# Sample index products of four samples side by side in 32-column strips, with seven gather buffers

### What does this kernel compute?

```python
def index_scores(q_idx, w_idx, k_idx):
    dots = jnp.einsum('bqhd,bkd->bqhk', q_idx, k_idx).astype(jnp.float32)
    return jnp.einsum('bqhk,bqh->bqk', jax.nn.relu(dots), w_idx.astype(jnp.float32)) * IDX_SCALE

def dsa_sample(q, kv_new, q_idx, w_idx, k_idx_new, cache_kv, cache_idx, page_table, rel_bias):
    b, t = q.shape[:2]
    past = page_table.shape[1] * PAGE_SIZE
    ...
    kidx_past = cache_idx[page_table].reshape(b, past, IDX_DIM)
    kidx_all = jnp.concatenate([kidx_past, k_idx_new], axis=1)
    q_pos = past + jnp.arange(t)
    sc = jnp.where(jnp.arange(n_keys)[None, None, :] <= q_pos[None, :, None],
                   index_scores(q_idx, w_idx, kidx_all), -jnp.inf)
    _, sel = lax.top_k(sc, n_sel)
```

### What was edited?

The products write 32 PSUM partitions each: four samples (0, 2, 4, 6, then 1, 3, 5, 7) go to four column strips of the array, and two samples share a strip and add up there. They are issued in two sets of eight products, behind the transposes of the fifth and of the eighth sample. Both halves of a sample are turned into one PSUM slot of 1024 columns and copied by one instruction, back into the buffer that was gathered into. There are seven such buffers; two gathers start at once, five more when VectorE has read the index queries of the samples, and the eighth when the sixth sample is turned. VectorE computes the row numbers, `w1` and the new token's products earlier. Eight of its top-k rounds move from beside the index products into the attention, where `ROUND_AT` has 18 entries, not 10. The copies of the attention's outputs move from VectorE to ScalarE.

```diff
-        A_IP = nA; nA += 16
+        A_IP = nA; nA += NB
...
-        ip = r1[:, 3848:5896].rearrange("p (s n) -> p s n", s=2)
-        kiT = r1[:, 0:1024].rearrange("p (s n) -> p s n", s=2)
+        idx_flat = qiz[:].rearrange("p a t -> p (a t)")
+        idx_slots = [r1[:, 3848:4872], r1[:, 4872:5896]] + [idx_flat[:, x * 1024:(x + 1) * 1024] for x in range(4)] + [r1[:, 0:1024]]
+        IDX_ORDER = (0, 2, 4, 6, 1, 3, 5, 7)
+        IDX_SETS = {4: range(0, 4), 7: range(4, 8)}
...
@@ TensorE
-            pe.wait_ge(new_ready, 2)
+            pe.wait_ge(new_ready, 1)
...
-            def idx_product(n):
-                b, g = divmod(n, 2)
-                pe.wait_ge(a_free, A_IP + n + 1)
-                return pe.matmul(sv(V_IS)[:, g, :], w1[:, b * 128:(b + 1) * 128], kiT[:, n % 2, :], start=(b == 0), stop=(b == 7),
-                                 skip_group_check=True)
-
-            for x in range(17):
-                if x < 16:
-                    b, g = divmod(x, 2)
-                    pe.wait_ge(pages_in[b % 2], 16 * (b // 2 + 1))
-                    pe.wait_ge(a_free, A_IP + x - 1)
-                    for y in range(4):
-                        c = g * 512 + y * 128
-                        mm = pe.transpose(sa(A_IP + x)[:, 0, y * 128:(y + 1) * 128], ip[:, b % 2, c:c + 128], ident)
-                    mm.then_inc(a_full, 1)
-                if x == 1:
-                    pe.wait_ge(v_free, V_IS - 1)
-                if x >= 1:
-                    mm = idx_product(x - 1)
+            def idx_products(at):
+
+                pe.wait_ge(a_free, A_IP + max(at) + 1)
+                for g in range(2):
+                    for x in at:
+                        b = IDX_ORDER[x]
+                        r = slice(32 * (b // 2), 32 * (b // 2) + 32)
+                        mm = pe.matmul(sv(V_IS)[r, g, :], w1[:, b * 128:(b + 1) * 128][:, r], idx_slots[x % 7][:, g * 512:(g + 1) * 512],
+                                       start=(b % 2 == 0), stop=(b % 2 == 1), skip_group_check=True)
+                return mm
+
+            pe.wait_ge(v_free, V_IS - 1)
+            for x in range(NB):
+                pe.wait_ge(pages_in[x % 7], 16 * (x // 7 + 1))
+                pe.wait_ge(a_free, A_IP + x - 1)
+                out = sa(A_IP + x).rearrange("p b n -> p (b n)")
+                for y in range(8):
+                    mm = pe.transpose(out[:, y * 128:(y + 1) * 128], idx_slots[x % 7][:, y * 128:(y + 1) * 128], ident)
+                mm.then_inc(a_full, 1)
+                if x in IDX_SETS:
+                    mm = idx_products(IDX_SETS[x])
             mm.then_inc(v_full, 1)
...
@@ ScalarE
-            for n in range(16):
-                act.wait_ge(a_full, A_IP + n + 1)
-                A(kiT[:, n % 2, :], sa(A_IP + n)[:, 0, :], ACT.Identity).then_inc(a_free, 1)
+            for x in range(NB):
+                act.wait_ge(a_full, A_IP + x + 1)
+                A(idx_slots[x % 7], sa(A_IP + x).rearrange("p b n -> p (b n)"), ACT.Identity).then_inc(a_free, 1)
...
+                if u >= 13 and u % 8 == 5 and u < NA:
+                    copy_group(act, u // 8 - 1)
...
+        def copy_group(act, x):
+            act.wait_ge(pv_done, 8 * x + 8)
+            nc.scalar.activation(oS[x % 2], psV[:, x % 2, 1, :], ACT.Identity).then_inc(o_copied, 1)
...
@@ VectorE
-            ROUND_AT = list(range(1, 20, 2))
+            ROUND_AT = list(range(1, 30, 2)) + [41, 44, 47]
...
-            for _ in range(8):
+            link(v.memset(w1, 0.0))
+            w1v = w1.rearrange("p (b x) -> p b x", x=144)
+            ...
+            v.tensor_tensor(irel[:, 0:64].rearrange("p (h b) -> p h b", h=H), qiz[:, :, SEQ:T],
+                            kidxT[:, SEQ:T].unsqueeze(1).broadcast_to([128, H, NB]), ALU.mult).then_inc(new_ready, 1)
+            for _ in range(6):
                 next(rounds)
...
-            for _ in range(15):
+            for _ in range(17):
                 next(rounds)
...
-            for _ in range(16):
+            for _ in range(8):
                 next(rounds)
             v.wait_ge(v_full, V_IS + 1)
...
-            def copy_group(x):
-
-                v.wait_ge(pv_done, 8 * x + 8)
-                v.tensor_copy(oS[x % 2], psV[:, x % 2, 1, :]).then_inc(o_copied, 1)
...
-                if u >= 13 and u % 8 == 5:
-                    copy_group(u // 8 - 1)
...
@@ GpSimd
-            for b in range(NB):
-                if b >= 2:
-                    g.wait_ge(a_full, A_IP + 2 * b - 2)
-                fetch(ip[:, b % 2, :], "cache_idx", IDX, b, pages_in[b % 2])
+            for x in range(NB):
+                if x == 2:
+                    g.wait_ge(queries_ready, 4)
+                    g.wait_ge(new_ready, 1)
+                if x == 7:
+                    g.wait_ge(a_full, A_IP + 6)
+                fetch(idx_slots[x % 7], "cache_idx", IDX, IDX_ORDER[x], pages_in[x % 7])
```

More of the change, by code:

```diff
@@ L428, in build @@
         mask_ready, top_done = sem("mask_ready"), sem("top_done")
-        pages_in = [sem(f"pages_in{x}") for x in range(2)]
-        IDX_IN = 16 * NB // 2
-        kv_rows = [sem(f"kv_rows{x}") for x in range(3)]
+        pages_in = [sem(f"pages_in{x}") for x in range(7)]
+        IDX_IN = (32, 16)
         lat_turned, lat_high, lat_split, kx_full, kx_squared, kx_dotted, page_sums, ss_ready = (sem(x) for x in (
@@ L870, in pe_program @@
             pe.wait_ge(a_free, n - 1)
-            pe.wait_ge(queries_ready, 1)
+            pe.wait_ge(queries_ready, 5)
             for h in range(H):
@@ L971, in value_pair @@
                 mm.then_inc(pv_done, 2)
-            pe.wait_ge(a_free, A_IP + 16)
+            pe.wait_ge(a_free, A_IP + NB)
             for p in range(-1, NP + 1):
@@ L1006, in latent_turn @@
             if j == 0:
-                pe.wait_ge(pages_in[b % 2], IDX_IN + 16 * (b // 2 + 1))
+                pe.wait_ge(pages_in[b % 2], IDX_IN[b % 2] + 16 * (b // 2 + 1))
             if p >= 2:
@@ L1119, in k_turn @@
                 n = A_KD + b * 4 + c4
-                pe.wait_ge(kv_rows[b % 3], 16 * (b // 3 + 1))
+                pe.wait_ge(pages_in[2 + b % 3], 16 + 16 * (b // 3 + 1))
                 pe.wait_ge(a_free, n - 1)
@@ L1556, in act_program @@
             latent_high(act, 0)
+            copy_group(act, 7)
             act_decode(act)
             act_tail(act)
+        def copy_group(act, x):
+            act.wait_ge(pv_done, 8 * x + 8)
+            nc.scalar.activation(oS[x % 2], psV[:, x % 2, 1, :], ACT.Identity).then_inc(o_copied, 1)
         def square_mix(act, x):
@@ L1924, in dve_program @@
             v.wait_ge(tab_loaded, 160)
+            v.tensor_scalar(rows_of[:], ptab[:], 8.0, sel[:, 80:81], ALU.mult, ALU.add).then_inc(rows_ready, 1)
             link(v.tensor_tensor(cosg, cosg, grow.unsqueeze(1).broadcast_to([128, 5, ROPE]), ALU.mult))
@@ L2005, in dve_program @@
             rounds = top_rounds()
-            ROUND_AT = list(range(1, 20, 2))
+            ROUND_AT = list(range(1, 30, 2)) + [41, 44, 47]
             v.wait_ge(v_full, V_BIAS + 1)
             v.tensor_scalar(g8, sv(V_BIAS)[0:8, 0, 0:384], -1.0, None, ALU.mult).then_inc(v_free, 1)
-            for _ in range(8):
+            link(v.memset(w1, 0.0))
+            w1v = w1.rearrange("p (b x) -> p b x", x=144)
+            for p0, c in ((0, 0), (64, 8)):
+                for odd in range(2):
+                    v.tensor_copy(w1v[p0:p0 + 64, :, c + odd:c + 8:2],
+                                  qiz[odd * 64:odd * 64 + 64, odd:8:2, SEQ:T].rearrange("p h b -> p b h")).then_inc(queries_ready, 1)
+            v.tensor_tensor(irel[:, 0:64].rearrange("p (h b) -> p h b", h=H), qiz[:, :, SEQ:T],
+                            kidxT[:, SEQ:T].unsqueeze(1).broadcast_to([128, H, NB]), ALU.mult).then_inc(new_ready, 1)
+            for _ in range(6):
                 next(rounds)
@@ L2023, in dve_program @@
             ins.then_inc(qrope_done, 1)
-            v.wait_ge(tab_loaded, 160)
-            v.tensor_scalar(rows_of[:], ptab[:], 8.0, sel[:, 80:81], ALU.mult, ALU.add).then_inc(rows_ready, 1)
-            link(v.memset(w1, 0.0))
             v.wait_ge(norm_done, len(normed))
             v.tensor_scalar(qcat[0:64, :, SEQ:T], qcat[0:64, :, SEQ:T], gT[0:64, G_KN:G_KN + 1], None, ALU.mult).then_inc(queries_ready, 1)
[L2029 to L2033, removed]
             v.tensor_copy(qd[:].rearrange("p (b h) -> p b h", b=NB), qz[:, :, SEQ:T].rearrange("p h b -> p b h")).then_inc(queries_ready, 1)
-            for _ in range(15):
+            for _ in range(17):
                 next(rounds)
@@ L2045, in dve_program @@
             v.tensor_scalar(wz[:], sel[:, 0:64], small[:, 8:9], None, ALU.mult).then_inc(new_ready, 1)
-            v.tensor_tensor(irel[:, 0:64].rearrange("p (h b) -> p h b", h=H), qiz[:, :, SEQ:T],
-                            kidxT[:, SEQ:T].unsqueeze(1).broadcast_to([128, H, NB]), ALU.mult).then_inc(new_ready, 1)
             v.wait_ge(v_full, V_WC + 2)
@@ L2190, in dve_program @@
```

(11 more changed lines are left out.)

### What does the profiler show before the change?

One profiled execution on the slowest core, in us unless ns is written; L12 is line 12 of the kernel. 1 busy time (PEld: TensorE's weight loads), 2 busy tenths in 40 slices (PEclk: granted clock), 3 DMA queues, 4 the chain that ended last, 5 costly groups with the idle time before them and its releaser, 6 DMA issues.

```text
span 1161.8 us, 22104 instructions
## 1 busy us (share of the span) xinstructions
PE 1125.1 (97%) x9038; PEld 983.1 (85%) x9038; DVE 686.5 (59%) x1541; ACT 398.9 (34%) x758; POOL 101.6 (9%) x155
## 2 busy tenths in 40 slices
PE   7999999898998999999999999899999999999998
PEld 5898886465575899999989777589999999999998
DVE  4545844979787587778886634545454545453440
ACT  4522323622577755555555424521011101000000
POOL 3100002001106300000000111100000000000000
PEclk9999999978999999999999999999999999999999
DMA  9997651022011202222213377513333333252341
GB/s 322 270 279 183 197 147 55 1 73 82 28 32 52 82 2 82 83 83 83 83 32 114 138 254 254 212 44 91 90 90 91 92 92 93 73 141 76 100 121 28
DMA packets 141874, 129.15 MB, mean 111 GB/s; under 512 B 17635, under 2 KB 135824, under 8 KB 139712
## 3 DMA queue, kind: packets, MB, share of 16 engines
q1 hardware_dynamic: 137184, 86.78, 25.4%
q0 software_dynamic: 4608, 41.23, 9.7%
HBM read 124.58 MB, written 3.41 MB: 110 GB/s over the span
## 4 chain that ended last, share of the span: by engine, by line
PE 85%; DVE 7%; ACT 3%; issue 2%; DMA 2%; POOL 0%; ACTq 0%; DVEq 0%; POOLq 0%
PE psV L1290 22%; PE psV L1033 15%; PE psA L1290 11%; PE psA L673 9%; PE psV L1158 4%; PE psV L946 3%; PE psA L1013 2%; PE psV L705 2%; PE psV L804 2%; PE psA L1083 2%; PE psV L969 1%; PE psA L955 1%; DMA r<-cache_idx,rows_of 1%; PE psV L714 1%; PE psA L1123 1%
## 5 line engine op out<-in xcount | busy, mean ns | idle before, releaser
L1033 PE MATMUL psV<-r_r,wide_r 128*128 128x260 f32 x1536 | 207.7, 288 | 2.8 <-DVE msk L2243 2.2
L1033 PEld LDWEIGHTS psV<-r_r,wide_r 128*128 128x128 f32 x1536 | 190.4, 189 | 5.3 <-issue 3.5
L1586 ACT ACTIVATE wring<-psV 128x512 f32<-128x512 f32 x128 | 76.3, 597 | 92.9 <-PE psV L1033 70.5
L1290 PE MATMUL psV<-qiz_r,wring_r 128*128 128x260 f32 x528 | 93.9, 283 | 0.0
L2444 DVE TENSOR_TENSOR wide<-wide,psV 128x520 f32<-128x520 f32 x22 | 15.3, 697 | 126.6 <-PE psV L1290 126.6
L2244 DVE TENSOR_REDUCE msk<-wring 128x8 f32<-128x512 f32 x128 | 86.4, 676 | 0.0
L1290 PEld LDWEIGHTS psV<-qiz_r,wring_r 128*128 128x128 f32 x528 | 76.2, 188 | 0.0
L673 PE MATMUL psA<-wide_r,wring_r 128*128 128x260 f32 x416 | 76.0, 285 | 0.0
L1290 PE MATMUL psA<-qiz_r,wring_r 128*128 128x260 f32 x352 | 70.9, 283 | 0.0
L1290 PE MATMUL psA<-qiz_r,r_r 128*128 128x260 f32 x352 | 70.9, 282 | 0.0
L1290 PE MATMUL psA<-hT_r,r_r 128*128 128x260 f32 x352 | 70.8, 283 | 0.0
(11 more groups left out here) (568 smaller groups left out, 2504.9 us busy)
## 6 DMA issues: line engine op xcount, KB each, us to landing
wring<-w_ffn_in SPq DMA_DIRECT2D x44, 512.0 KB, 3.7
wide<-w_ada SPq DMA_DIRECT2D x11, 1024.0 KB, 7.4
wring<-w_ffn_out SPq DMA_DIRECT2D x16, 704.0 KB, 4.6
tok<-w_ada SPq DMA_DIRECT2D x9, 1024.0 KB, 5.4
wring<-w_in SPq DMA_DIRECT2D x24, 256.0 KB, 5.9
wring<-w_out SPq DMA_DIRECT2D x8, 512.0 KB, 5.8
wide<-w_out SPq DMA_DIRECT2D x2, 2048.0 KB, 7.9
r<-w_ada SPq DMA_DIRECT2D x3, 1024.0 KB, 10.7
```

Source lines behind the costliest of these rows:

```text
L1033: mm = pe.matmul(kx[m % 2][:, hf, :], w, wtab[:, b % 2, l, 2 * k + hf, :], start=(k == 0 and w is high and l == 0), stop=(k == 1 and w is ...
L1290: mm = pe.matmul(out[:, hf, 0:HT], w[:, k, :], x[:, hf * HT:(hf + 1) * HT], start=(k0 + k == 0 and x is xh and w is high), stop=(k0 + k == ...
L1586: A(sq2[m % 2].rearrange("p (x n) -> p x n", x=2), kx[m % 2][:, :, 0:256], ACT.Square).then_inc(kx_squared, 1)
```

### What were the times without the change?

| | before |
|---|---|
| time, median of 3 runs | 1165.07 us (1163.37 to 1166.27) |
| the profiled execution, its own time | 1163.57 us |
| its span in the trace | 1161.8 us |
| TensorE (matmul) busy | 1125.1 us, 97% |
| VectorE busy | 686.5 us, 59% |
| ScalarE busy | 398.9 us, 34% |
| GpSimd busy | 101.6 us, 9% |
| chain that ended last | PE 85%, DVE 7%, ACT 3%, issue 2%, DMA 2% |

### What was expected?

The prediction took TensorE to bound the sample index stage. Saving 9.5 us there and some 0.5 from an earlier new-token product, less a net loss of 5 on VectorE, gave a net gain of 5: 1160 us, range 1155 to 1167.

### What happened to the run time?

The kernel now needs 0.67% more time.

The kernel after takes 1175.12 us (median of 18 runs, 1171.11 to 1179.31), the kernel before beside it 1167.39 us (18 runs): a ratio of 1.0067, 95% interval 1.0049 to 1.0086. It is slower, by about 8 us. The profiled execution took 1173.57 us with a span of 1171.8 (before: 1163.57 and 1161.8).

The account below looks back on a forecast made before the run.

Parts of the forecast that it names:

- Its account of the stage: Sample index stage, first transpose to max with 0: about 18 us instead of 27.9, saving 9.5.
- the price of the eight top-k rounds in the attention: Prompt attention: eight rounds of about 1.5 us move in; five cost 4 us in the first stretch, three 2 more later.
- the net loss of 5: Prompt attention: what VectorE pays back, 4 us in the first stretch, 2 in the second, less 1 from copies leaving.
- The new token's product would come 0.5 us earlier: Ahead of the sample index stage: an earlier new-token product saves some 0.5 us more.
- 4 and 1: Prompt attention losses: 4 us in the first stretch; in the second, 2 more with 1 given back by later copies.
- The rival: Index stage: strips don't overlap, stage about 27 us, loss of 5 stays, kernel 1169 us; no chance of its own given.

### Why was the prediction wrong?

The prediction was 1160 us, 5 us faster; measured was a kernel 0.67% slower (1175.12 against 1167.39 us). Its account of the stage held in the main, with 7.6 us saved. The step that failed is the price of the eight top-k rounds in the attention, and with it the net loss of 5: in the traces the attention took 13.0 us longer, and 7.2 of the 8.0 us of error are in its second half. Two terms that it put at nothing, TensorE's clock and the gathers that now start early, belong to the miss.

The main cause, outright: eight rounds, 12 us of VectorE's work, used to run beside index products that TensorE needed 28 us for. The strips make TensorE's part short, but VectorE's work stays, and neither in the attention nor beside the shorter products was there room for it. With those eight rounds left out, so that part of the top-k is missing, and everything else as in the kernel after, the kernel took 1161.87 us, a ratio to before of 0.997 (0.9946 to 0.9993) instead of 1.0067 (1.0049 to 1.0086). So even with this work gone altogether the gain was 0.3%, less than was forecast with it.

Point by point:

- **The stage would take about 18 us and save 9.5.** (By its own terms, 27.9 less 18, that is 9.9.) From the first transpose to the max with 0 it took 20.3 us (27.9 before): 7.6 saved. Eight products in strips took 1.9 us at full clock, as estimated (2), and eight at full width 7.1. The Trainium skill, in "TensorEngine Tiling (Array Packing)", Overview, gives up to four times where the small dimension is at most 32; the trace has 3.7 (7.1 by 1.9). The second set took 3.6 us, since TensorE had waited 3.8 us for the last gather and the granted clock stood at 0.50. With full-width products alone put back, in the same two sets, the kernel took 1184.67 us, a ratio of 1.0155: in this order the strips are worth some 10 us.
- **The new token's product would come 0.5 us earlier.** It came 4.1 later; 1.8 of that stood before the gathers start and is not put down to the change. The gathers in turn were taken as free. They were not: seven of them shared the DMA engines with the load of the bias table, which took 9.5 us instead of 5.4, and TensorE waited 3.1 us. With the gathers held back until that load was in, it took 5.8 us and the traced span was 1168.8 us instead of 1171.8; the medians (1171.58 us, ratio 1.0061) don't resolve it.
- **VectorE would pay part back, a net loss of 5.** This is the failed step. The attention took 104.9 us from the max with 0 to the latent stage, before 91.9: a loss of 13.0. The first half lost 4.8 us and the second 8.2, where 4 and 1 had been forecast. The sum took VectorE's added work less its free time in two stretches; in the second it counted 3.8 us of free time against three rounds of 1.5. Both engines hand work to each other in every step, so free time in one step may not be of use to another in which VectorE is behind. That is the likely reason why added work costs more than the free time leaves over, but no run tests it apart.
- **The clock was left out.** While VectorE held TensorE up (TensorE 8.1 of 10 us busy from 328 to 338), the granted clock fell from 1.00 to 0.50 and stayed there for 31 us. With 18 dummy matmuls in TensorE's gaps it stayed at 1.00 there, and the second half took 51.4 us instead of 54.9. The kernel as a whole then took 1172.69 us (ratio 1.0052, 1.0027 to 1.0077), which isn't apart from the kernel after. Another trace without the long stretch at 0.50, that of the kernel with the copies on VectorE, had the second half at 48.7 us. Over the whole attention the two agree, 100.7 and 100.5 us instead of 104.9: some 4 of the 13.0 us go with the low clock, and the rest is there without it. This rests on single traces. The Trainium skill describes something like it in "TensorE: Matmul & The Clock Gate", "A second HAM failure mode: psum-queue depth-cycling": short idle times between groups of matmuls, frequent enough, make the clock swing between its levels. The trace after agrees in part: no single wait in the stretch before the fall was above 0.9 us, but the clock did not swing, it stayed low for 31 us, and what TensorE waited for there was VectorE.
- **The rival was that the strips don't overlap.** It was the wrong one. They overlapped, and the kernel was slower nonetheless.

Putting the rounds back beside the products was no way out: it took 1175.89 us (ratio 1.0075). VectorE then finished 7.0 us behind TensorE, and TensorE began the attention at half clock for 12 us. Of the 28 us of before, both engines needed nearly all (VectorE waited 1.25 us at their end); shortening one alone gave 1.2 us (27.1 against 28.3). The copies' move to ScalarE isn't shown to be a cause either: with them back on VectorE the kernel took 1173.48 us (ratio 1.0071, 1.0035 to 1.0107), no faster by the times.

The sum of the two traces: 1.8 us late by a slower clock, which isn't put down to the change; 2.3 more until the stage, where 3.1 of waiting are the table's; 7.6 saved in the stage; 13.0 lost in the attention: +9.5, of +10.0 between the spans.

What stays open: what exactly makes the clock fall. One run with the copies on VectorE had TensorE busy for only 6.31 of 10 us at clock 1.00 and lost the clock for a few us only; ten runs of that program lay between 1166.86 and 1180.21 us, with mean clocks from 0.983 down to 0.965.

### What carries over to other kernels?

Before you shorten one engine's part of a stage, look at what another engine does beside it: work that was hidden there is not moved for nothing, and its price in the new place is to be read from how full *both* engines are there, plus what idle time does to TensorE's clock. Count as a term of its own every transfer that now starts earlier, against whatever load shares its time. And test the pieces apart: here the strips were worth 10 us against full-width products in the same order, and 7.6 in the stage against the kernel before, while the eight rounds in the attention cost 11 against leaving them out.

### What did the runs show of the hardware?

- Four 32-column strips of TensorE ran side by side on different data in float32: products of 512 columns in different strips started 0.01 to 0.02 us apart, and eight took 1.9 us at full clock, against 7.1 at full width.
- The granted clock can stay at 0.50 for 31 us although TensorE is busy 29.3 of them.
- A load of 1 MB took 9.5 to 10.3 us in five traces in which seven gathers of 0.5 MB ran beside it, and 5.4 and 5.8 us in two in which they did not.
- The same program's runs differ by up to 13 us (1166.86 to 1180.21), and the two slowest have a lower mean clock (0.965) than the two fastest (0.983); single profiled executions of two kernels are not enough to rank them within 0.5%.
